# Sums of squares by four 32-column matmuls side by side, in two batches

**Trace summary.** One profiled execution on the slowest core, in us unless ns is written; L12 is line 12 of the kernel. 1 busy time (PEld: TensorE's weight loads), 2 busy tenths in 40 slices (PEclk: granted clock), 3 DMA queues, 4 the chain that ended last, 5 costly groups with the idle time before them and its releaser, 6 DMA issues.

```text
span 2186.9 us, 30574 instructions; the slowest of 8 cores (2174.8 to 2186.9 us)
## 1 busy us (share of the span) xinstructions
PE 2069.1 (95%) x10176; PEld 981.6 (45%) x10176; DVE 1413.9 (65%) x1859; ACT 1165.5 (53%) x1504; POOL 113.7 (5%) x182
## 2 busy tenths in 40 slices
PE   5989999899999999999898899989999999999995
PEld 2535445354444444444354444534444444444442
DVE  6466384656799259944775656566569952997276
ACT  2575437662777157723447652575447731875055
POOL 0000000000000000000000000000000000000005
PEclk9999999999999999999999999999999999999997
DMA  9354443536445474365453533424344345524534
GB/s 185 81 133 80 76 92 68 95 56 93 68 68 75 67 114 74 50 98 93 64 102 59 92 73 68 87 58 78 68 87 78 52 80 102 94 53 72 89 68 154
DMA packets 56715, 182.81 MB, mean 84 GB/s; under 512 B 5099, under 2 KB 22251, under 8 KB 44790
## 3 DMA queue, kind: packets, MB, share of 16 engines
q0 software_dynamic: 23408, 140.89, 40.2%
q1 hardware_dynamic: 33158, 39.98, 6.4%
HBM read 304.91 MB, written 16.82 MB: 147 GB/s over the span
## 4 chain that ended last, share of the span: by engine, by line
PE 83%; ACT 5%; DVE 5%; issue 3%; DMA 2%; SPq 0%; DVEq 0%; ACTq 0%; POOLq 0%
PE ps L642 28%; PE ps L352 24%; PE ps L662 14%; PE ps L484 5%; PE ps L613 5%; PE ps L690 2%; DVE arena L1182 1%; ACT L819 1%; ACT arena L819 1%; PE ps L384 1%; PE ps L385 1%; ACT arena L890 1%; PE ps L734 1%; PE ps L437 1%; DMA ws_sb<-wpk 1%
## 5 line engine op out<-in xcount | busy, mean ns | idle before, releaser
L642 PE MATMUL ps<-h_sb,ws_sb 128*128 128x512 bf16 x2816 | 609.1, 379 | 0.0
L352 PE MATMUL ps<-h_sb,ws_sb 128*128 128x512 bf16 x1792 | 429.6, 394 | 37.6 <-ACT arena L824 24.0
L1402 DVE SCALAR_TENSOR_TENSOR arena<-arena,cv_sb 128x1024 f32<-128x1024 bf16 x352 | 433.5, 1281 | 41.6 <-ACT arena L1008 38.6
L642 PEld LDWEIGHTS ps<-h_sb,ws_sb 128*128 128x128 bf16 x2816 | 275.6, 98 | 332.2
L662 PE MATMUL ps<-arena,ws_sb 128*128 128x512 bf16 x1408 | 307.8, 379 | 0.0
L768 ACT ACTIVATE arena<-x_sb 128x1024 bf16<-128x1024 f32 x88 | 92.8, 1055 | 376.0 <-DVE x_sb L1409 263.6
L352 PEld LDWEIGHTS ps<-h_sb,ws_sb 128*128 128x128 bf16 x1792 | 177.7, 101 | 256.5 <-issue 74.1
L1003 ACT ACTIVATE arena<-ps 128x1024 bf16<-128x1024 f32 x176 | 180.0, 1023 | 105.4 <-PE ps L642 102.5
L1008 ACT ACTIVATE arena<-ps,cv_sb 128x1024 f32<-128x1024 f32 x176 | 211.6, 1203 | 18.9 <-DVE arena L1378 18.9
L662 PEld LDWEIGHTS ps<-arena,ws_sb 128*128 128x128 bf16 x1408 | 137.7, 98 | 166.2
L1480 POOL DMA_DIRECT2D ws_sb<-wpk x152 | 80.4, 532 | 1956.5 <-PE ps L352 766.3
(11 more groups left out here) (150 smaller groups left out, 2117.5 us busy)
## 6 DMA issues: line engine op xcount, KB each, us to landing
ws_sb<-wpk POOLq DMA_DIRECT2D x92, 1024.0 KB, 10.6
ws_sb<-wpk POOLq DMA_DIRECT2D x32, 704.0 KB, 8.4
ws_sb<-wpk POOLq DMA_DIRECT2D x16, 768.0 KB, 8.8
x_sb<-xT SPq DMA_DIRECT2D x32, 256.0 KB, 10.3
outT<-arena SPq DMA_DIRECT2D x32, 256.0 KB, 2.7
ws_sb<-wpk POOLq DMA_DIRECT2D x12, 512.0 KB, 8.1
arena<-scr_rs SPq DMA_DIRECT2D x11, 512.0 KB, 5.4
scr_u<-arena SPq DMA_DIRECT2D x8, 512.0 KB, 5.9
```

The costliest lines, as they stand in the source:

```text
L352: ins = e.matmul(out, w_, r_, start=i == 0, stop=i == len(pairs) - 1)
L642: ins = e.matmul(bank(2 * p + t), wv[:, kc, hs(ji)], hh[kc][t], start=kc == 0, stop=kc == 7)
L1402: e.scalar_tensor_tensor(out=ac, in0=z[:, k:k + T], scalar=cvc(l, C_FW + (gv * 22 + j) * 3 + k), in1=ac, op0=ALU.mult, op1=ALU.add).then_i ...
```

**Timings so far.**

- time, median of 3: 2188.7 us
- profiled execution: 2186.9 us, its span 2186.9 us
- cores, shortest to longest span: 2174.8 to 2186.9 us
- mean granted TensorE clock, median of each die: 0.976 and 0.977
- TensorE matmul busy: 2069.1 us (95%)
- VectorE, ScalarE busy: 1413.9 us (65%), 1165.5 us (53%)
- chain of waits on TensorE: 83% of the span
- `act_root` (L773) waiting for the last of the sums (L385): 37.7 us in 11 waits
- matmuls of the MLP's up projection (L642), x2816: 609.1 us busy, 0.0 us idle ahead of them
- matmuls of the MLP's down projection (L662), x1408: 307.8 us busy, 0.0 us idle ahead of them

**Reference program.**

```python
def rmsnorm(x, g):
    xf = x.astype(jnp.float32)
    y = xf * lax.rsqrt(jnp.mean(xf * xf, axis=-1, keepdims=True) + EPS)
    return (y * g.astype(jnp.float32)).astype(x.dtype)

for i in range(DEPTH):                     # 2; x is (8, 2048, 1024)
    h = rmsnorm(x, g_mix[i])
    ...                                    # HGRN2 recurrence and convolution module, gated merge y
    x = x + y @ w_out[i]
    hf = rmsnorm(x, g_ffn[i])
    up = causal_dwconv(hf @ w_up[i], ffn_conv_w[i], ffn_conv_b[i])
    x = x + (jax.nn.silu(up[..., :D_FF]) * up[..., D_FF:]) @ w_down[i]
    gate = jax.nn.sigmoid(rmsnorm(x, g_ple[i]) @ w_ple_gate[i])
    x = x + gate * (p[i] @ w_ple_proj[i])
return rmsnorm(x, g_final)
```

**Modification.** The matmul of ones uses 32 columns of the matrix of ones instead of 128. Four such matmuls, one for each quarter of the 1024 tokens, write to four ranges of 32 partitions of one PSUM bank. They are issued in two batches, blocks 0 to 3 and blocks 4 to 7, and the squares lie in eight buffers instead of three. `act_root` works on 128 partitions by 256 columns, and `sp_root` writes from four partitions. The last stage keeps its sums, with other buffers.

```diff
-        acc_sq = [A(NSCR + i * 2048, T) for i in range(3)]
+        acc_sq = [A(55296 + i * 2048, T) for i in range(8)]
...
-        def pe_sums(e, st, oc):
-            e.wait_ge(s_sq.h, s_sq.at((st, oc)))
-            if oc == 0:
+        def pe_sums(e, st, i):
+            if i == 0:
                 e.wait_ge(*last(6))
-                e.wait_ge(*last(7))
-            sq = acc_sq[oc % 3]
-            e.matmul(bank(6), ones, sq[:, 0:512], start=oc == 0, stop=oc == 7)
-            e.matmul(bank(7), ones, sq[:, 512:1024], start=oc == 0, stop=oc == 7).then_inc(s_asum.h, s_asum.tick((st, oc)))
-            emptied[6] = emptied[7] = s_aln, st
-
-        def pe_sums_left(e, st):
-            for oc in range(5 if st[1] == "mix" else 6, 8):
-                pe_sums(e, st, oc)
+            for oc in range(4 * i, 4 * i + 4):
+                e.wait_ge(s_sq.h, s_sq.at((st, oc)))
+                for j in range(4):
+                    ins = e.matmul(bank(6)[32 * j:32 * j + 32, 0:256], ones[:, 0:32], acc_sq[oc][:, 256 * j:256 * j + 256],
+                                   start=oc == 0, stop=oc == 7)
+            ins.then_inc(s_asum.h, s_asum.tick((st, i)))
+            emptied[6] = s_aln, st
...
# pe_mixer and pe_ffn, behind the first group of the stage (pe_ple, pe_end: in place of pe_sums(..., 6) and (..., 7))
-                    pe_sums_left(e, before(st))
+                    pe_sums(e, before(st), 1)
# pe_mixer, behind the output projection's group oc
-                if oc > 2:
-                    pe_sums(e, st, oc - 3)
+                if oc == 6:
+                    pe_sums(e, st, 0)
# pe_ffn, pe_ple, behind group oc
-                if oc > 1:
-                    pe_sums(e, st, oc - 2)
+                if oc == 5:
+                    pe_sums(e, st, 0)
...
# act_square
-            if oc >= 3:
-                e.wait_ge(s_asum.h, s_asum.at((st, oc - 3)))
-            e.activation(out=acc_sq[oc % 3], in_=xh(oc, hf), func=AF.Square).then_inc(s_sq.h, s_sq.tick((st, oc)))
+            e.activation(out=acc_sq[oc], in_=xh(oc, hf), func=AF.Square).then_inc(s_sq.h, s_sq.tick((st, oc)))
# act_root
-            e.wait_ge(s_asum.h, s_asum.at((st, 7)))
-            e.activation(out=acc_rs, in_=pair(3), func=AF.Ln, bias=EPS, scale=1.0 / D).then_inc(s_aln.h, s_aln.tick(st))
+            rs = acc_rs[:, 0:256]
+            e.wait_ge(s_asum.h, s_asum.at((st, 1)))
+            e.activation(out=rs, in_=bank(6)[:, 0:256], func=AF.Ln, bias=EPS, scale=1.0 / D).then_inc(s_aln.h, s_aln.tick(st))
             e.wait_ge(s_aln.h, s_aln.at(st))
-            e.activation(out=acc_rs, in_=acc_rs, func=AF.Exp, scale=-0.5).then_inc(s_rs.h, s_rs.tick(st))
+            e.activation(out=rs, in_=rs, func=AF.Exp, scale=-0.5).then_inc(s_rs.h, s_rs.tick(st))
...
# VectorE's GLU product, which reuses the buffers of the squares
-                if cc == 2 and t == 0 and before(st):
-                    e.wait_ge(s_asum.h, s_asum.at((before(st), 7)))
+                if cc == 1 and t == 0 and before(st):
+                    e.wait_ge(s_asum.h, s_asum.at((before(st), 1)))
...
# sp_root
-            e.dma_start(out=scr_rs[hf], in_=acc_rs[0:1, :]).then_inc(s_.h, s_.tick(st, 16))
+            e.dma_start(out=scr_rs[hf].rearrange("o (j n) -> (o j) n", j=4), in_=acc_rs[0:128:32, 0:256]).then_inc(s_.h, s_.tick(st, 16))
```

More of the change, by code:

```diff
@@ L703, in pe_ple @@
                 if oc == 0:
[L704 to L707, removed]
+                    pe_sums(e, before(st), 1)
+                elif oc == 5:
+                    pe_sums(e, st, 0)
         def end_bank(i, k):
@@ L715, in pe_end_sum @@
                 e.wait_ge(*last(6 + t))
-            e.matmul(bank(6 + t), ones, acc_sq[oc % 3][:, sl(t)], start=oc == 0, stop=oc == 7).then_inc(s_asum.h, s_asum.tick((END, t, oc)))
+            e.matmul(bank(6 + t), ones, acc_sq[5 + oc % 3][:, sl(t)], start=oc == 0, stop=oc == 7).then_inc(s_asum.h, s_asum.tick((END, t, oc)))
             emptied[6 + t] = s_aln, (END, t)
@@ L744, in pe_end @@
                 if i == 0:
-                    pe_sums(e, before(END), 6)
-                    pe_sums(e, before(END), 7)
+                    pe_sums(e, before(END), 1)
                 elif i > 1:
@@ L1032, in act_end_square @@
                 e.wait_ge(s_asum.h, s_asum.at((END, t, oc - 3)))
-            e.activation(out=acc_sq[oc % 3][:, sl(t)], in_=xt(oc, END[2], t), func=AF.Square).then_inc(s_sq.h, s_sq.tick((END, t, oc)))
+            e.activation(out=acc_sq[5 + oc % 3][:, sl(t)], in_=xt(oc, END[2], t), func=AF.Square).then_inc(s_sq.h, s_sq.tick((END, t, oc)))
         def act_end_root(e, t):
```

**Predicted.** TensorE, busy for 95% of the span, was taken as the bound. Sums of about 2.1 us against 3.4 a stage would spare 1.3 to 1.6, or 14 to 18 us in eleven stages: 2172 us, 0.8% less, range 2160 to 2186.

**Effect.** Change in run time: -0.61%.

| | before | after |
|---|---|---|
| time, median | 2188.7 us | 2170.1 us |
| ratio of the runs, with 95% interval | | 0.9939 (0.9924 to 0.9954) |
| span of the slowest core, profiled execution | 2186.9 us | 2171.7 us |
| mean span of the eight cores, profiled execution | 2182.7 us | 2160.7 us |
| mean granted clock of that slowest core | 0.974 | 0.971 |

The kernel is 0.6% faster by the ratio, 18.6 us by the medians of five executions each. Executions over 1.5% longer than the fastest of their kernel (2347.6 and 2416.7 us before, 2495.3 us after) are in these medians but in no ratio and no mean over eight cores of this document; without them the two medians are 2186.9 and 2170.0 us. In the profiled executions the mean of the cores fell by 22 us, the slowest core by 15.

A forecast was written before the change was run, and what follows sets the result against it.

The forecast's parts named there:

- What is removed: TensorE, eleven stages with sums: 16 matmuls of 512 columns each go, 3.4 us a stage, 38 us in all.
- The price of a group of four: TensorE, sums of a stage: eight groups of four narrow matmuls on different partition ranges take 1.2 to 1.9 us.
- The changes of tile shape: TensorE, around each batch: about 0.08 us a change, perhaps 0.1 to 0.2; 0.3 to 0.8 us for a stage's four.
- The sum of a stage: TensorE, each stage's sums: about 2.1 us against 3.4, sparing 1.3 to 1.6 us, 14 to 18 us in eleven stages.
- come off the end nearly whole: Whole kernel: what TensorE is spared at the sums should shorten the total time by nearly as much.
- The rival, no overlap and 2193 us: Sums on TensorE: a group's four matmuls don't overlap, 32 take the old 3.4 us plus four shape changes; no separate chance.
- ScalarE's shorter roots and missing waits: ScalarE, off the path: no wait for a third buffer, logarithm and exponential on 256 instead of 1024 columns; next to nothing.

The follow-up runs named there:

- run 5: The change with all narrow matmuls of a stage writing to the same 32 partitions; no ratio, mean of cores 0 to 3 2187.1 us against 2177.2 for the kernel before.
- run 4: The change with each group of four narrow matmuls issued where its block's pair stood before; ratio to the kernel before 0.9951 (0.9931 to 0.9970), median 2174.4 us.

**Why the prediction was right in the time and wrong in two of its steps.**

The prediction was 2172 us, within 2160 to 2186; measured were 2170.1 us, a ratio of 0.9939 (0.9924 to 0.9954). The main cause is as forecast: TensorE is the engine that these stages wait for, and its sums became cheap because four matmuls that write to different ranges of 32 partitions run at the same time. With everything of the change but the narrow matmuls (the batches, the eight buffers, the short roots) the kernel took the time of before, ratio 1.0004 (0.9993 to 1.0014). With all narrow matmuls writing to one range a batch of 16 took 1.92 us instead of 0.62, and an MLP stage 231.84 us instead of 229.24; with wide matmuls in the same batches it takes 231.38.

- **What is removed: right.** The prediction took 3.4 us for a stage's 16 wide matmuls; eight of them hold TensorE for 1.73 us in the run with wide batches.
- **The price of a group of four: wrong in size.** The prediction's sum has 1.2 to 1.9 us for eight groups, so 0.15 to 0.24 us for one. No run shows this term. Its upper end is four times the 0.06 us between two matmuls of 128 columns on the full 128*128 tile, which say nothing of matmuls on different partition ranges; its lower end was the author's estimate. What the traces show in its place is starts 3 to 4 ns apart within a group and 109 ns, once 120, from group to group: a group costs 0.11 us, the time of a single matmul of 256 columns (0.109 us in run 5). Eight groups are 0.9 us.
- **The changes of tile shape: right in kind, and in size at the low end.** Assumed were 0.3 to 0.8 us a stage. A run of narrow matmuls costs 0.22 us beside its groups (about 0.10 us in, 0.12 us out, run 4), so the two runs of a stage cost 0.44 us. With each group issued alone behind its block, which makes seven or six runs to a stage instead of two, the cores' mean rose by 7.3 us, and by some 10 us at equal clock (51 x 0.22 = 11).
- **The sum of a stage: too high.** Assumed 2.1 us, measured 1.3. TensorE was spared 23.5 us, not 14 to 18. Besides, the prediction's own terms add up to 1.5 to 2.7 us, so 0.7 to 1.9 us spared a stage; its 1.3 to 1.6 us do not follow from them, and the measured 2.1 us lie outside either.
- **That it would come off the end nearly whole: wrong.** On one chip the cores' mean fell by 17.7 us, from 2177.0 to 2159.3, while the mean granted clock fell from 0.9778 to 0.9756. Taken as time at half clock, (1 - 0.9778) x 2177 x 2 = 97 us became (1 - 0.9756) x 2159 x 2 = 105 us. By this estimate the 8 to 9 us more at half speed cost about 4 us of the 6 us that are missing between 23.5 and 17.7; the other 2 us are not settled. The prediction held no term for the clock. Why less of it was granted is open, except as far as the next point goes.
- **One place where the clock falls is shown, not the whole loss.** At the head of the last stage TensorE now comes to the sums sooner than ScalarE has squared the last block: the wait was 1.38 us and became 1.9 to 2.6 us, and behind it the clock fell to its lower level for 3.4 us on all cores of both profiled executions, which it did not do there before; eight matmuls then took 3.48 us instead of 1.89. Issuing the batch one group later kept the clock up there, but a wait of 2.69 us for ScalarE came up right behind it, and only 1 to 2 us were won. The last stage as a whole takes 71.1 us, 1.2 us more than with wide matmuls in the same batches, but as long as before (71.2). More was lost in the second layer's mixers, between the third and the fourth output projection: 255.6 and 256.1 us against 254.2 before, with 19.2 and 20.5 us at the lower level against 11.1, although TensorE has 2.1 us less to do there (255.8 and 15.4 us with wide matmuls in the same batches, so that part of it may come from the batches' places or differ from one execution to another). Nothing was tried on that stretch.
- **The rival, no overlap and 2193 us: not what happened,** but it is what happens when the ranges are the same. That rival put the kernel 4 us above before; with one range it was 9.9 us above (cores 0 to 3 of another chip), of which 5 us are the changes of tile shape and, by an estimate from the mean granted clock (0.9759 against 0.9782), some 5 us the clock. The order of issue, which the prediction did not speak of, doesn't matter within a batch: with the four blocks of one quarter in a row the kernel was as fast, 0.9931 (0.9911 to 0.9951), where the change run beside it had 0.9919 (0.9894 to 0.9945).
- **ScalarE's shorter roots and missing waits: right.** They brought nothing by themselves, as the ratio of 1.0004 shows.

So two errors nearly cancelled, and that the time came out within 2 us was luck: the saving was put 6 to 9 us too low, and 6 us of it, which the prediction did not expect to lose, were lost on the way.

**What to carry to other kernels.**

A sum over partitions wants only one row of output, so its matmul can be narrowed to 32 columns, and four of them on different partition ranges ran here in the time of one (0.11 us for the four, 0.109 us for one); group them in long runs, since each run costs two changes of tile shape, 0.22 us here. Price such a group as one matmul plus a fixed cost per run, and test the overlap by sending all to one range. Where the freed engine reaches a stretch that another engine paces, look for a longer wait and a lower clock behind it, as at the head of the last stage here (a wait of 1.9 to 2.6 us instead of 1.38, and 3.4 us at half the clock), and read what a change is worth from the stretches at full clock and from the cores' mean as well as from the slowest core. Compare such stretches with the kernel before itself as well as with a stand-in: here the two disagree on the last stage (71.2 and 69.9 us) while the ratio of their whole times is 1.0004.

**What the runs showed of the hardware that was not expected.**

In one run the order of issue within a batch was changed, so that the four matmuls of one partition range came one behind the other and then those of the next range. The 16 still took 0.65 us, with starts in fours 13 ns apart and the fours 110 to 120 ns apart. Sixteen that all wrote to one range took 1.92 us. So, as far as starts can tell, a matmul that waits for its range did not hold up the later ones of other ranges. Had it held them up, the first range's four would have started some 109 ns apart, as they did when all wrote to one range; the starts with the changed order show fours instead. The trace does not say which range a start belongs to, and the last start was that of the last matmul issued, so this speaks against a strict order of starts without proving another.
